# Bank-wise PSUM and a new order at the mixer output and at the halves' ends of a hybrid decoder block

## The chip, the cores and the metric

The kernel runs on the 8 cores of one Trainium2 chip. Each core computes one sequence of the batch; the cores share nothing but the weights' contents. The metric is the device time in microseconds (us) of the slowest core, as the median of several runs. All times below are us unless marked ns.

## The reference, cut to what matters

```python
D_MODEL, BATCH, SEQ, PLE_DIM, D_FF = 1024, 8, 2048, 256, 2816
ALPHA = 2.0 ** 0.25

def swiglu(x, w_in, w_out):
    gate, up = jnp.split(x @ w_in, 2, axis=-1)
    return (jax.nn.silu(gate) * up) @ w_out

def token_mixer(h, ...):
    cb, cc, ch, su, g_conv, g_ssm = jnp.split(h @ w_in, ...)   # 4 x 512, 2 x 1024 columns
    z = causal_depthwise_conv(cc * ch, conv_w, conv_b)
    y_conv = (cb * z) @ conv_w_out
    s = jax.nn.gelu(s5_scan(su, ...))                          # diagonal state space
    ga, gb = jnp.split(s @ w_glu, 2, axis=-1)
    merged = jax.nn.sigmoid(g_conv) * y_conv + jax.nn.sigmoid(g_ssm) * (ga * jax.nn.sigmoid(gb))
    return merged @ w_out

x = layer_norm(ALPHA * x + 0.5 * swiglu(x, ffn1_w_in, ffn1_w_out), ln1_g, ln1_b)
x = layer_norm(ALPHA * x + token_mixer(x, ...), ln2_g, ln2_b)
x = layer_norm(ALPHA * x + 0.5 * swiglu(x, ffn2_w_in, ffn2_w_out), ln3_g, ln3_b)
e = (p @ ple_w_in) * jax.nn.sigmoid(x @ ple_w_gate)
x = layer_norm(ALPHA * x + e, ln4_g, ln4_b)
```

Inputs and output are float32; x is (8, 2048, 1024). The matmuls run on bfloat16 copies.

## The kernel before

A core works through its sequence in two halves (m = 0, 1) of 1024 rows, eight tiles (s = 0 to 7) of 128 rows each. A half has four sublayers, each with a LayerNorm behind it: FFN 1 (stage st 0), mixer, FFN 2 (stage st 1), gated embedding. The residual X stays in SBUF as float32; XT is its transposed bfloat16 copy, which the next sublayer's matmuls read.

**One list sets the order of everything.** `psum_order()` returns the uses of PSUM in the order in which TensorE makes them. TensorE, ScalarE and VectorE each walk this list and emit their own part of every use, so the list is also the program order of these three engines; SyncE (loads of x, gains and biases, stores of the output) and GpSimd (weight loads, x_t, and the `pow` that makes a tile's 1/deviation) have programs of their own that wait for entries of the list. The entries are:

- `("f", m, st, f, th)`: an FFN unit, hidden block f for 512 rows th: 16 matmuls of 128x512 (line 551), gate in one bank and up in the next. ScalarE takes Silu of the gate into TMPA (L833), VectorE multiplies (L1186), which frees the banks. `UNITS` lists the units: f 0 to 3 with th 0, f 0 to 3 with th 1, then the others. The units of th 1 read tiles 4 to 7 of XT.
- `("o", m, st, s)`: FFN output tile s, 44 matmuls (L564). `("mo", m, s)`: mixer output tile s, 16 matmuls (L720).
- `("t", m, ln, s)`: eight transposes of tile s of X (L534) from a bfloat16 cast XB; one bank. ScalarE evacuates into XT (L773).
- `("pg", m, s)`, `("pe", m, s)`: gate (16 matmuls, L731) and embedding (4 matmuls, L743) of tile s. ScalarE takes the sigmoid (L913), VectorE multiplies (L1302) and runs the last LayerNorm.
- the mixer's: `cc` (two banks), `su`, `cb`, `ut`, `e` (two banks), `gx`, `gc`, `y` (two banks), `st`, `gs` (two banks), `ga`. `gx` is the first half of `gc` for blocks below PRE = 4, whose `gc` then needs one bank. Rotations and scans on VectorE stand behind each `e` (L1209) and behind some `gc`.

In the text t, o, pg and so on carry the tile's number: t7, o6, pg7.

**A LayerNorm tile.** VectorE sums `scal * x + psum` (L982, this frees the banks) and prepares (L1005); ScalarE squares X with an accumulator and throws the squares away, into XB (L787, `square`); VectorE forms the variance (L996); GpSimd raises to -0.5 (L440); VectorE applies gain and bias (L1017, `ln_out`). ScalarE then casts the tile into XB (L792, `cast`); XB has two buffers by parity of s. At `o` the ln_out follows its own sum; at `mo` and `pe` it follows the sum of the next tile (`behind`).

**PSUM before.** There are eight banks of 512 float32 per partition. Every use takes a pair, number `PSN[key] % 4`; the use n waits until the use n - 4 is freed (`s_free`, four semaphores).

**Order before.** At the mixer output: mo0, mo1, mo2, t0, mo3, t1, mo4, t2, ... mo7, t5, unit 0 of FFN 2, t6, units 1 and 2, t7, unit 3, unit 4. At the end of a half: ..., t4, pg2, pe2, pg3, pe3, o6, t5, pg4, pe4, o7, t6, pg5, pe5, pg6, pe6, (first half only: unit 0 of the next half), t7, pg7, pe7. The first unit of FFN 2 waits until t0 to t3 are evacuated, unit 4 for t4 to t7.

## Time and profile before

| | |
|---|---|
| median of 3 runs | 1525.35 (1525.04 to 1761.88) |
| profiled execution | 1523.42; span of the slowest core, core 0, 1522.2; the others 1517.2 to 1521.4 |
| TensorE busy | 1432.5, 94% of the span |
| VectorE, ScalarE, GpSimd busy | 716.0, 422.7, 150.9 |
| granted TensorE clock, mean | 0.980 of full speed on core 0 |
| output tiles o0 and o1 of FFN 2, half one | 9.66 each |
| start of o7, FFN 2, on TensorE in half one, half two | 736.73, 1473.37 |

The span runs from the first to the last instruction of a core. Busy time of TensorE counts overlapping matmuls once. PE is TensorE, DVE VectorE, ACT ScalarE, POOL GpSimd, SP SyncE. A time in brackets behind a row is the idle time of the engine before it, with the engine and line whose semaphore ended it. The clock is granted at two levels, full (2.4 GHz) and 0.50 (1.2 GHz).

### The profile page before, as it was taken

What the parts mean: (1) busy time and instruction counts of PE and PEld (TensorE: products, weight loads), DVE (VectorE), ACT (ScalarE), POOL (GpSimd) and SP (SyncE); (2) the same over time, 40 slices, a digit from 0 to 9 for tenths busy, and PEclk for the clock granted to TensorE, in tenths of its full rate; (3) what the DMA queues carried; (4) which work ended last, traced back from release to release, by engine and by line L of the source; (5) the groups of instructions that cost most, each with busy time, mean ns of one, the idle gap of its engine ahead of it and who ended that gap; (6) DMA issues with size and microseconds to landing.
All of it is one profiled execution on the core that took longest, in us unless ns stands there. A gap on an engine that the chain in (4) does not pass through costs nothing.

```text
span 1522.2 us, 20144 instructions; the slowest of 8 cores (1517.2 to 1522.2 us)
## 1 busy us (share of the span) xinstructions
PE 1432.5 (94%) x7136; PEld 661.5 (43%) x7136; DVE 716.0 (47%) x1180; ACT 422.7 (28%) x608; POOL 150.9 (10%) x212
## 2 busy tenths in 40 slices
PE   5998999999997999999979999999999899999993
PEld 2444444444443444444434444444444344444441
DVE  1687534387467222236741113436845742223576
ACT  2113223422225311124331111333232441111332
POOL 1100000000002010011220000000000210101111
PEclk9999999999899999999989999999989999999997
DMA  9885750324732588261458983012473319664111
GB/s 152 132 140 124 120 138 1 91 53 76 119 67 41 92 152 136 50 97 42 98 109 158 205 164 56 1 56 50 72 129 84 56 35 164 121 110 56 42 42 56
DMA packets 51377, 140.29 MB, mean 92 GB/s; under 512 B 19920, under 2 KB 28112, under 8 KB 46160
## 3 DMA queue, kind: packets, MB, share of 16 engines
q0 software_dynamic: 31712, 106.96, 43.1%
q1 hardware_dynamic: 19568, 32.03, 6.5%
q8 instruction: 61, 1.00, 0.3%
q14 instruction: 36, 0.29, 0.1%
HBM read 235.45 MB, written 10.49 MB: 162 GB/s over the span
## 4 chain that ended last, share of the span: by engine, by line
PE 78%; DVE 13%; issue 3%; ACT 2%; DMA 2%; POOL 1%; DVEq 0%; ACTq 0%; POOLq 0%
PE psall L551 33%; PE psall L564 17%; DVE arena L959 4%; PE psall L613 4%; PE psall L695 4%; PE psall L665 2%; DVE arena L982 2%; DVE arena L1005 2%; PE psall L720 2%; PE psall L663 2%; PE psall L601 2%; PE psall L700 2%; PE psall L708 2%; PE psall L649 2%; PE psall L731 2%
## 5 line engine op out<-in xcount | busy, mean ns | idle before, releaser
L551 PE MATMUL psall<-arena 128*128 128x512 bf16 x2816 | 613.6, 380 | 26.0 <-DMA arena<-ffn_w_in 18.4
L551 PEld LDWEIGHTS psall<-arena 128*128 128x128 bf16 x2816 | 275.1, 98 | 358.6 <-issue 31.8
L1186 DVE TENSOR_TENSOR arena<-arena,psall 128x512 bf16<-128x512 f32 x176 | 120.9, 687 | 403.0 <-ACT arena L833 387.5
L564 PE MATMUL psall<-arena 128*128 128x512 bf16 x1408 | 308.5, 379 | 0.4 <-ACT arena L913 0.4
L833 ACT ACTIVATE arena<-psall 128x512 f32<-128x512 f32 x176 | 105.0, 597 | 474.9 <-PE psall L551 430.3
L564 PEld LDWEIGHTS psall<-arena 128*128 128x128 bf16 x1408 | 136.9, 98 | 163.2 <-issue 1.3
L787 ACT ACTIVATE arena<-arena 128x1024 bf16<-128x1024 f32 (+1 forms) x64 | 67.6, 1057 | 232.2 <-DVE arena L982 225.5
L982 DVE SCALAR_TENSOR_TENSOR arena<-arena,psall 128x1024 f32<-128x1024 f32 x48 | 58.6, 1220 | 126.6 <-PE psall L564 116.1
L440 POOL TENSOR_TENSOR arena<-arena 128x1 f32<-128x1 f32 x64 | 69.7, 1090 | 403.3 <-DVE arena L996 403.3
L959 DVE TENSOR_TENSOR arena<-arena 128x16 f32<-128x16 f32 (+8 forms) x188 | 98.7, 525 | 20.7 <-ACT arena L828 2.8
L417 POOL DMA_DIRECT2D arena<-ffn_w_in x88 | 46.9, 539 | 477.5 <-PE psall L551 397.6
L1017 DVE SCALAR_TENSOR_TENSOR arena<-arena 128x1024 f32<-128x1024 f32 x64 | 82.0, 1284 | 25.8 <-POOL arena L440 24.4
L1005 DVE SCALAR_TENSOR_TENSOR arena<-arena 128x1024 f32<-128x1024 f32 x64 | 82.1, 1283 | 5.4 <-DVE arena L991 1.1
L731 PE MATMUL psall<-arena 128*128 128x512 bf16 x256 | 61.8, 398 | 20.9 <-ACT arena L773 20.9
L792 ACT ACTIVATE arena<-arena 128x1024 bf16<-128x1024 f32 x48 | 50.7, 1057 | 104.5 <-DVE arena L1017 104.5
L720 PE MATMUL psall<-arena 128*128 128x512 bf16 x256 | 60.6, 395 | 0.0
L695 PE MATMUL psall<-arena 128*128 128x512 bf16 x256 | 60.5, 379 | 0.0
L613 PE MATMUL psall<-arena 128*128 128x512 bf16 x256 | 56.6, 379 | 3.2 <-ACT arena L773 2.8
L904 ACT ACTIVATE arena<-psall 128x1024 f32<-128x1024 f32 x32 | 32.8, 1024 | 77.1 <-PE psall L700 74.4
L773 ACT ACTIVATE arena<-psall 128x1024 bf16<-128x1024 bf16 x48 | 48.3, 1006 | 0.0
L534 PE MATMUL psall<-arena 128*128 128x128 bf16 x384 | 29.2, 219 | 19.9 <-ACT arena L792 19.3
L731 PEld LDWEIGHTS psall<-arena 128*128 128x128 bf16 x256 | 25.3, 102 | 52.1 <-issue 27.6
(121 smaller groups left out, 975.2 us busy)
## 6 DMA issues: line engine op xcount, KB each, us to landing
arena<-ffn_w_in POOLq DMA_DIRECT2D x88, 512.0 KB, 10.9
arena<-ffn_w_out POOLq DMA_DIRECT2D x8, 1536.0 KB, 20.6
arena<-ffn_w_out POOLq DMA_DIRECT2D x8, 1280.0 KB, 18.2
arena<-x SPq DMA_DIRECT2D x16, 512.0 KB, 19.1
arena<-mix_w_g_ssm POOLq DMA_DIRECT2D x8, 1024.0 KB, 9.9
out<-arena SPq DMA_DIRECT2D x16, 512.0 KB, 2.7
arena<-mix_w_g_conv POOLq DMA_DIRECT2D x8, 768.0 KB, 7.3
arena<-x_t POOLq DMA_DIRECT2D x4, 1024.0 KB, 12.7
```

The lines of the kernel that those rows point to most:

```text
L551: ins = pe.matmul(bank(key, h), lhsT=w[:, k, 128 * h:128 * h + 128], rhs=XT[:, k, th * 512:(th + 1) * 512], start=k == 0, stop=k == 7)
L564: ins = pe.matmul(bank(key, h), lhsT=H[:, k, s * 128:(s + 1) * 128], rhs=WOUT[:, k, h * 512:(h + 1) * 512], start=k == 0, stop=k == NF - 1)
L613: ins = pe.matmul(bank(full_key, h), lhsT=w[:, k, c0:c0 + 128], rhs=XT[:, k, th * 512:(th + 1) * 512], start=k == 0, stop=k == 7)
L695: pe.matmul(b0, lhsT=wgs[:, k, :], rhs=XT[:, k, hs], start=k == 0, stop=k == 7)
L720: ins = pe.matmul(bank(key, h), lhsT=MG[:, k, s * 128:(s + 1) * 128], rhs=WMO[:, k, h * 512:(h + 1) * 512], start=k == 0, stop=k == 7)
L731: ins = pe.matmul(bank(key, hf), lhsT=XT[:, k, s * 128:(s + 1) * 128], rhs=WS8[sl[hf]][:, k, :], start=k == 0, stop=k == 7)
L833: act.activation(out=TMPA[u % 2], in_=bank(key, 0), func=AF.Silu).then_inc(s_silu, 1)
L959: chain(dve.tensor_tensor(o, a, b, op))
L982: ins = dve.scalar_tensor_tensor(out=x, in0=x, scalar=scal, in1=src, op0=ALU.mult, op1=ALU.add, accum_out=st[:, 0:1])
L1005: chain(dve.scalar_tensor_tensor(out=t, in0=x, scalar=st[:, 1:2], in1=gain, op0=ALU.add, op1=ALU.mult))
L1017: dve.scalar_tensor_tensor(out=x, in0=t, scalar=LNS[n % 2][:, 5:6], in1=bias, op0=ALU.mult, op1=ALU.add).then_inc(s_y, 1)
L1186: free(dve.tensor_tensor(H[:, f, th * 512:(th + 1) * 512], TMPA[u % 2], bank(key, 1), ALU.mult), key)
```

## The change

It does the following:

- **Banks.** `banks_of_uses()` walks the list and gives a use one bank or two, from a running place among the eight; a pair that would pass bank 7 starts at bank 0. A use waits for the last users of just its banks. There is one `s_free` semaphore per starting bank.
- **Mixer output.** The order becomes mo0 to mo3, t0, mo4, t1, mo5, t2, mo6, t3, mo7, unit 0, t4, unit 1, t5, unit 2, t6, unit 3, t7, unit 4. ScalarE squares tiles 3 to 6 behind the evacuations of t0 to t3, casts tile s + 2 behind these, and writes the squares to `JUNK`; the temporaries of this LayerNorm leave TMPA.
- **End of a half.** pg5 and pe5 come ahead of o7: o6, t5, pg4, pe4, pg5, pe5, o7, t6, pg6, pe6, (unit 0 of the next half), t7, pg7, pe7. ScalarE squares embedding tile 6 behind the evacuation of t7.
- **x_t of the second half**, rows th 1: three quarters are loaded behind pg6, the rest behind pg7.

```diff
@@ -67,8 +67,8 @@

 CCN = {k[1:]: i for i, k in enumerate([k for k in mixer_order() if k[0] == "cc"])}
 UNITS = [(f, th) for th in range(2) for f in range(4)] + [(f, th) for f in range(4, NF) for th in range(2)]
+AHEAD = 1
 UN = {u: i for i, u in enumerate(UNITS)}
-AHEAD = 1


 def psum_order():
@@ -97,13 +97,13 @@
                 out.append(("t", m, 1, 7))
         for s in range(8):
             out.append(("mo", m, s))
-            if s > 1:
-                out.append(("t", m, 2, s - 2))
+            if 3 <= s < 7:
+                out.append(("t", m, 2, s - 3))
         for i in range(len(UNITS)):
             unit(m, 1, i)
-            if i in (0, 2):
-                out.append(("t", m, 2, 6 + i // 2))
-        embed_at = {3: (0,), 4: (1,), 5: (2, 3), 6: (4,), 7: (5, 6)}
+            if i < 4:
+                out.append(("t", m, 2, 4 + i))
+        embed_at = {3: (0,), 4: (1,), 5: (2, 3), 6: (4, 5), 7: (6,)}
         for s in range(8):
             out.append(("o", m, 1, s))
             if s > 0:
@@ -117,6 +117,25 @@


 PSN = {k: i for i, k in enumerate(psum_order())}
+ONE_BANK = ("su", "cb", "ut", "st", "gx", "ga", "t")
+
+
+def banks_of_uses():
+
+
+    out, last, seen, b = {}, {}, [0] * 8, 0
+    for k in psum_order():
+        n = 1 if k[0] in ONE_BANK or k[0] == "gc" and k[2] < PRE else 2
+        if b + n > 8:
+            b = 0
+        out[k] = (b, seen[b], [p for p in {last[i]: 0 for i in range(b, b + n) if i in last}])
+        seen[b] += 1
+        last.update((i, k) for i in range(b, b + n))
+        b = (b + n) % 8
+    return out
+
+
+BANKS = banks_of_uses()


 def weight_order():
@@ -299,22 +318,23 @@
     GB4 = [HF[:, 6:22, 64 * i:64 * i + 64] for i in (2, 3)]
     EEp = [view(ZZ1o, F32, [16, 64]), HF[:, 6:22, 256:320]]
     T0 = view(TO, F32, [1024])
-    T_LN = [[T0, T0], [T0, view(R1o + 16 * KB, F32, [1024])], [T0, T0]]
+    JUNK = view(ZZ1o, BF16, [1024])
+    T_LN = [[T0, T0], [view(R1o + o * KB, F32, [1024]) for o in (16, 20)], [T0, T0]]
     PSALL = es.enter_context(nc.psum_tensor("psall", [128, 4096], F32))

     def bank(key, h=0):
-        b = 2 * (PSN[key] % 4) + h
+        b = BANKS[key][0] + h
         return PSALL[:, 512 * b:512 * b + 512]

     def pair(key):
-        b = 2 * (PSN[key] % 4)
+        b = BANKS[key][0]
         return PSALL[:, 512 * b:512 * b + 1024]

     def sem(name):
         return es.enter_context(nc.semaphore(name))

     s_full = sem("psum_full")
-    s_free = [sem("psum_free%d" % i) for i in range(4)]
+    s_free = [sem("psum_free%d" % i) for i in range(8)]
     s_x = [sem("x_loaded%d" % i) for i in range(8)]
     s_out = [sem("out_stored%d" % i) for i in range(8)]
     s_gb = sem("gb_loaded")
@@ -353,10 +373,10 @@
         eng.wait_ge(s_full, PSN[key] + 1)

     def free(ins, key):
-        ins.then_inc(s_free[PSN[key] % 4], 1)
+        ins.then_inc(s_free[BANKS[key][0]], 1)

     def wait_freed(eng, key):
-        eng.wait_ge(s_free[PSN[key] % 4], PSN[key] // 4 + 1)
+        eng.wait_ge(s_free[BANKS[key][0]], BANKS[key][1] + 1)

     x_v = x_d.rearrange("(m c s) d -> m c s d", m=2, s=8)
     o_v = out_d.rearrange("(m c s) d -> m c s d", m=2, s=8)
@@ -429,9 +449,9 @@
             a, b = WCH[ci]
             pool.dma_start(out=WOUT[:, a:b, :], in_=wo_d[st][:, a:b, :]).then_inc(s_wo[ci], 16)

-        def load_xt(m, th):
-            pool.dma_start(out=XT[:, :, th * 512:(th + 1) * 512],
-                           in_=xt_d[m, th].rearrange("p (k c) -> p k c", k=8)).then_inc(s_xt[th], 16)
+        def load_xt(m, th, a=0, b=512):
+            pool.dma_start(out=XT[:, :, th * 512 + a:th * 512 + b],
+                           in_=xt_d[m, th].rearrange("p (k c) -> p k c", k=8)[:, :, a:b]).then_inc(s_xt[th], 16)

         def rstd(m, ln, s):
             n = tile_no(m, ln, s)
@@ -503,9 +523,12 @@
                 if m == 0 and ln == 3 and s == 3:
                     full(pool, ("pg", 0, 3))
                     load_xt(1, 0)
+                if m == 0 and ln == 3 and s == 6:
+                    full(pool, ("pg", 0, 6))
+                    load_xt(1, 1, 0, 384)
                 if m == 0 and ln == 3 and s == 7:
                     full(pool, ("pg", 0, 7))
-                    load_xt(1, 1)
+                    load_xt(1, 1, 384, 512)
                     load_f(1, 0, 2)
                     load_f(1, 0, 3)
                 rstd(m, ln, s)
@@ -516,9 +539,8 @@

         def take(key):
             assert next(order) == key, key
-            n = PSN[key]
-            if n >= 4:
-                pe.wait_ge(s_free[n % 4], n // 4)
+            for p in BANKS[key][2]:
+                wait_freed(pe, p)

         def weights(key):
             i = WSLOT[key]
@@ -541,7 +563,7 @@
             if f % 2 == 1:
                 pe.wait_ge(s_wb[WSLOT[wkey]], 16 * (FWN[wkey] + 1))
             if f == 0 and st == 0:
-                pe.wait_ge(s_xt[th], 16 * (m + 1))
+                pe.wait_ge(s_xt[th], 16 * (m + 1) + 16 * m * th)
             if f == 0 and st == 1:
                 for i in range(4):
                     wait_freed(pe, ("t", m, 2, 4 * th + i))
@@ -591,7 +613,8 @@

         def mixer_use(m, key):
             kind, full_key = key[0], (key[0], m) + key[1:]
-            b0, b1 = bank(full_key, 0), bank(full_key, 1)
+            b0 = bank(full_key, 0)
+            b1 = bank(full_key, 1) if kind not in ONE_BANK and not (kind == "gc" and key[1] < PRE) else b0
             if kind == "su":
                 s = key[1]
                 w = WS8[weights(("su", m))]
@@ -779,9 +802,9 @@
                 act.wait_ge(s_z4, 8 * m + s + 1)
             else:
                 wait_freed(act, src_key)
-            if s >= 2 and l < 3:
+            if s >= 2 and l in (0, 2):
                 full(act, ("t", m, l + 1, s - 2))
-            x, unused = X[:, s, :], XB[s % 2]
+            x, unused = X[:, s, :], JUNK if l == 1 else XB[s % 2]
             if l == 3:
                 x, unused = x.rearrange("p (a b) -> p a b", a=16), EEp[s % 2]
             act.activation(out=unused, in_=x, func=AF.Square, accum_out=LNS[n % 2][:, 4:5]).then_inc(s_sq, 1)
@@ -836,7 +859,8 @@

         def mixer_use(m, key):
             kind, full_key = key[0], (key[0], m) + key[1:]
-            b0, b1 = bank(full_key, 0), bank(full_key, 1)
+            b0 = bank(full_key, 0)
+            b1 = bank(full_key, 1) if kind not in ONE_BANK and not (kind == "gc" and key[1] < PRE) else b0
             if kind == "su":
                 full(act, full_key)
                 free(act.activation(out=SU4[:, :, key[1], :], in_=b0.rearrange("p (g j) -> p g j", g=32),
@@ -927,19 +951,24 @@
             elif kind == "t":
                 m, ln, s = key[1:]
                 evac_t(m, ln, s)
-                if s < 7 and ln != 2 or s < 5:
+                if ln == 2:
+                    if s < 4:
+                        square(m, 1, s + 3, ("mo", m, s + 3))
+                    if s < 6:
+                        cast(m, 1, s + 2)
+                elif s < 7:
                     cast(m, ln - 1, s + 1)
-                elif s == 5:
-                    cast(m, 1, 6)
-                    cast(m, 1, 7)
+                elif ln == 3:
+                    square(m, 3, 6, None)
             elif kind == "mo":
                 m, s = key[1:]
-                square(m, 1, s, key)
-                if s == 1:
-                    cast(m, 1, 0)
+                if s < 3 or s == 7:
+                    square(m, 1, s, key)
+                if s in (1, 2):
+                    cast(m, 1, s - 1)
             elif kind == "pg":
                 gate(*key[1:])
-            elif kind == "pe":
+            elif kind == "pe" and key[2] != 6:
                 square(key[1], 3, key[2], None)
             elif kind != "tp":
                 mixer_use(key[1], (kind,) + key[2:])
@@ -1244,7 +1273,8 @@

         def mixer_use(m, key):
             kind, full_key = key[0], (key[0], m) + key[1:]
-            b0, b1 = bank(full_key, 0), bank(full_key, 1)
+            b0 = bank(full_key, 0)
+            b1 = bank(full_key, 1) if kind not in ONE_BANK and not (kind == "gc" and key[1] < PRE) else b0
             if kind == "cc":
                 ct, th = key[1:]
                 full(dve, full_key)
```

## Rows read from the trace of the kernel before

**Rows 1.** waits of TensorE: who waited for whom, us in total, times, longest

```profile
PE psall L731 <- ACT arena L773: 20.9, 4, 10.0
PE psall L534 <- ACT arena L792: 19.3, 12, 3.0
```

**Rows 2.** timeline of TensorE, mixer output, half one: start, us, what, [idle before <-releaser]

```profile
449.64 10.52 PE L720 MATMUL psall<-arena 128*128 128x512 bf16 x48
463.14 0.61 PE L534 MATMUL psall<-arena 128*128 128x128 bf16 x8 [2.98 <-ACT arena L792]
463.59 5.30 PE L720 MATMUL psall<-arena 128*128 128x512 bf16 x16
...
496.25 0.61 PE L534 MATMUL psall<-arena 128*128 128x128 bf16 x8 [1.17 <-ACT arena L792]
...
504.05 4.26 PE L551 MATMUL psall<-arena 128*128 128x512 bf16 x19
```

**Rows 3.** timeline of VectorE, mixer output, half one

```profile
456.95 1.22 DVE L982 SCALAR_TENSOR_TENSOR arena<-arena,psall 128x1024 f32<-128x1024 f32 x1
...
460.45 1.28 DVE L1017 SCALAR_TENSOR_TENSOR arena<-arena 128x1024 f32<-128x1024 f32 x1
...
461.65 1.21 DVE L982 SCALAR_TENSOR_TENSOR arena<-arena,psall 128x1024 f32<-128x1024 f32 x1
```

**Rows 4.** timeline of TensorE, mixer, both halves

```profile
340.61 7.03 PE L649 MATMUL psall<-arena 128*128 128x512 bf16 x24 [2.53 <-DVE arena L1261]
...
378.80 3.45 PE L665 MATMUL psall<-arena 128*128 128x512 bf16 x8
...
1115.62 3.42 PE L665 MATMUL psall<-arena 128*128 128x512 bf16 x8
```

**Rows 5.** timeline of TensorE, end of half one and start of half two

```profile
769.94 5.85 PE L731 MATMUL psall<-arena 128*128 128x512 bf16 x16 [8.30 <-ACT arena L773]
...
788.35 3.83 PE L551 MATMUL psall<-arena 128*128 128x512 bf16 x17 [1.33 <-DMA arena<-x_t]
```

**Rows 6.** busy time by stretch: length, each engine, granted clock, DMA share, GB/s

```profile
769.90:774.50 4.60, 4.56 (x11) 1.65 (x12) 0.49 (x1) 0.00 (x0) 0.00 (x0) 0.50 0.28 114
```

**Rows 7.** timeline of ScalarE: a cast, then square and evacuation, then t7's evacuation

```profile
461.83 1.06 ACT L792 ACTIVATE arena<-arena 128x1024 bf16<-128x1024 f32 x1 [2.42 <-DVE arena L1017]
...
735.97 1.06 ACT L787 ACTIVATE arena<-arena 128x1024 bf16<-128x1024 f32 x1 [4.21 <-DVE arena L982]
...
737.03 1.00 ACT L773 ACTIVATE arena<-psall 128x1024 bf16<-128x1024 bf16 x1
...
768.67 1.02 ACT L773 ACTIVATE arena<-psall 128x1024 bf16<-128x1024 bf16 x1
```

**Rows 8.** timeline of VectorE, mixer, both halves

```profile
348.69 0.69 DVE L1275 SCALAR_TENSOR_TENSOR arena<-arena,psall 128x512 f32<-128x512 f32 x1 [0.35 <-PE psall L665]
...
351.27 0.69 DVE L1275 SCALAR_TENSOR_TENSOR arena<-arena,psall 128x512 f32<-128x512 f32 x1 [0.17 <-PE psall L665]
...
375.26 1.28 DVE L1275 SCALAR_TENSOR_TENSOR arena<-arena,psall 128x512 f32<-128x512 f32 x2 [0.24 <-DVE arena L959]
...
1113.84 1.28 DVE L1275 SCALAR_TENSOR_TENSOR arena<-arena,psall 128x512 f32<-128x512 f32 x2 [0.24 <-DVE arena L959]
```

**Rows 9.** timeline of VectorE, ends of the halves

```profile
722.43 1.23 DVE L1302 TENSOR_TENSOR arena<-psall,arena 128x1024 f32<-128x1024 f32 x1 [2.17 <-ACT arena L913]
...
734.60 1.22 DVE L982 SCALAR_TENSOR_TENSOR arena<-arena,psall 128x1024 f32<-128x1024 f32 x1
...
739.88 1.28 DVE L1017 SCALAR_TENSOR_TENSOR arena<-arena 128x1024 f32<-128x1024 f32 x1 [0.51 <-POOL arena L440]
...
743.33 1.23 DVE L1302 TENSOR_TENSOR arena<-psall,arena 128x1024 f32<-128x1024 f32 x1 [2.17 <-ACT arena L913]
...
1511.49 1.23 DVE L1302 TENSOR_TENSOR arena<-psall,arena 128x1024 f32<-128x1024 f32 x1 [4.74 <-ACT arena L913]
```

**Rows 10.** DMA issues, 664 to 672: KB, us from issue to landing

```profile
arena<-p_t POOLq DMA_DIRECT2D x1, 512.0 KB, 6.3
```

## What I expect, and why

> Times are us in the first half of the sequence, profile of core 0, unless said; U0, U1, ... are the FFN units in the order of `UNITS`. A hole is idle time of TensorE (PE).
>
> **What bounds the kernel now.** I read the page first: PE is busy for 1432.5 of the span's 1522.2, so its holes and its time at half clock are all that a new order can win. The waits of PE name the largest: transposes behind the mixer output wait for ScalarE's (ACT's) casts, 19.3 in twelve waits, and `pg 7`, the last gate of a half, waits for the evacuation of t7, up to 10.0 [rows 1]. The timelines then say what stands behind each.
>
> *Mixer output.* The reader should see PE start mo0 at 449.64, stand still for 2.98 before t0 at 463.14, and reach U4 at 507.50 (504.05 and one unit) [rows 2]. A block of 16 matmuls takes 3.62 and starts the next after 3.45 (three in 10.52), a transpose 0.45: twelve and eight of them are 45, and the stretch is 57.86. On VectorE (DVE) one LayerNorm tile takes 4.70 (sums at 456.95 and 461.65), more than the 3.90 of a `mo` and a transpose: where nothing is late, DVE sets the pace [rows 3].
>
> *Mixer.* `gx 2,1` waits 2.53 for DVE's evacuation of `cb 3,0`, four uses back in PSUM [rows 4].
>
> *Ends of the halves.* PE stands 8.30 before pg7: ACT, in order, does square 6 and a Silu first. U4 of half two then waits 1.33 for x_t [rows 5].
>
> The granted clock falls from 2.4 to 1.2 GHz around such holes: 0.50 from 769.9 to 774.5 [rows 6]. There pg7 takes 5.85, not 3.62 (2.23 lost), and behind the 2.98 mo3 takes 5.30 (1.68 lost) [rows 2, 5].
>
> **Part 1, mixer output: 7.5 and 7.1.** t0 moves behind mo3. ACT squares tiles 3 to 6 behind the evacuations of t0 to t3, and its dump is no longer the transposes' input, so no square waits for a transpose. After a sum starts, an ln_out follows at 3.50 and the next sum 1.20 later [rows 3]. A cast starts 1.38 after its ln_out, the transpose 1.31 after the cast, PE goes on 1.27 after the start of an evacuation it needs [rows 2, 3, 5, 7].
> - Sum 1 at 456.95, then each 4.70, the last at 485.15. Can ACT hold this? Between two ln_outs it needs 1.38, then cast 1.06, evacuation 1.00 and square 1.06 [rows 3, 7], together 4.5, and some 0.3 for accumulator and variance, less 0.1 per overlap of instructions: 4.6 to 4.8. I take 4.70; there is no margin.
> - Casts 0 to 5 start at 461.83 and each 4.70 later, so transposes not before 463.14, 467.84, 472.54, 477.24.
> - PE: mo3 at 459.98 without a hole and at full clock, t0 463.43, mo4 463.87, t1 467.84 (hole 0.4), mo5, t2 472.54 (0.6), mo6, t3 477.24 (0.6), mo7 477.69 to 481.3.
> - U0 needs t3 evacuated. That stands behind cast 4 (480.63) on ACT: 481.6, so U0 starts at 482.9, hole 1.5. Then t4 486.3, U1, t5, U2, t6 494.1, U3, t7 498.0.
> - ln_outs 6 and 7 come at 488.65 and 490.4, casts 6 and 7 by 494: t6 and t7 wait for nothing. Silu's table load falls on ACT at 488 behind square 7 and holds up neither.
> - U4 follows t7 directly and needs its evacuation: 498.7 + 1.3 = 500.0, a hole of 1.5 that a unit covered before.
>
> 507.50 - 500.0 = 7.5. The second half has 0.4 less to win (all twelve waits 19.3, the first six, of which first and last are shown, 9.84 [rows 1, 2]).
>
> **Part 2, one-bank uses: 3.6 and 1.0.** `gx 2,1` follows `gx 1,1` in its bank and starts at 337.9; the 1.7 at half clock behind the hole goes too, so PE is 4.4 ahead at `gc 0`. DVE is next. It was 0.2 late there for PE and does its four `gc` in 2.5 instead of 348.69 to 351.96: 1.0 gained, and from there it is full up to `gc 7` [rows 8]. `gc 2,0` lies in a bank of `gc 7,0`, free at 375.26 + 0.69 - 1.0 = 374.95; PE takes it at 375.1, not 378.80: 3.7, I keep 3.6 [rows 4, 8]. In the second half DVE waits for nothing to speak of; `gc 7,0` is free at 1113.84 + 0.69, so `gc 2,0` moves from 1115.62 to 1114.6: 1.0 [rows 4, 8]. Bounds: 0, if DVE keeps all, and 4.4 + 2.5. The half clock among the small `y` matmuls I leave as it is.
>
> Edits at nothing: the other holes of the mixer wait for data, not banks; pairs on odd banks are read by the same instructions; of more waits per `take`, o0 with 22 extra ones takes 9.66 like o1. Where a pair skips bank 7 it may wait three uses back, in FFN units 7 us, long freed.
>
> **Part 3, ends of the halves: 4.75 and 4.45, less the clock.** Tile 5's embedding comes before o7.
> - pg4 ends at 736.0 as before. pg5 needs t5 evacuated (at 737.03): 738.3. pe5 needs pg4's bank: 743.4. o7 needs pe4's, freed by the product that starts at 743.33: 744.7 to 754.4, t6 to 754.8 [rows 5, 7, 9].
> - DVE's order embed 4, embed 5, sum o7 is what it did with 2, 3 and o6, 722.43 to 734.60, 12.17. So sum o7 starts at 743.33 + 12.17 = 755.50; o7 is in time by 1.1 [rows 9].
> - On ACT t6's evacuation stands behind the square of o7, 2.43 after the sum: 757.93; pg6 starts at 759.2. **This is a new hole of 4.4** [rows 7, 9]; the 8.30 before pg7 goes.
> - Then pg6, pe6, U0 of half two to 767.1, t7 to 767.6. ACT has done gate 6, table load and Silu, square 6 now stands behind: evacuation 767.7, pg7 768.95. To U4 it is 3.45 + 0.86 + 3 x 3.45 = 14.65 (`pe` is 4 matmuls): 783.6 instead of 788.35, 4.75.
> - This counts on x_t: three quarters are issued behind pg6, one behind pg7, in 1024 pieces of 256 bytes, with 11 to go. p_t moves 2048 such pieces and lands after 6.3 [rows 10]. On POOL's queue the new wait for pg6 stands ahead of the rstd of tile 6, whose variance is later still; the two weight blocks and the rstd of tile 7 behind the second piece come no later than now.
> - Second half, no U0 there, times less 736.64 (o7 starts at 736.73 and 1473.37): cast of o7 at 755.50 + 5.28 + 1.38 = 762.16, t7 763.5, evacuation 764.2, pg7 765.45 to 769.07, its product in DVE behind gate 7 at 770.4, against 1511.49 - 736.64 = 774.85: 4.45. The 10.7 behind that product stay [rows 7, 9].
> - The clock: 4.4 of idle time lies between 2.98 (1.68 lost behind it) and 8.30 (2.23) [rows 2, 5]. I take 1.7 for each end, nearest to the first; 0 and 2.2 are the bounds. 3.05 and 2.75 are left.
>
> A rule speaks against the split of x_t. "DMA: Bandwidth & Descriptors" of the Trainium skill (Specifications) puts the smallest transfer at line rate at 512 bytes, with a read-modify-write below. If by that a 256-byte piece cost as much as one of today's 1 KB pieces, the last quarter would land as long behind pg7 as all of x_t does now, the wait of 1.3 would stay, and the sum would be 23.6. The p_t row speaks for less.
>
> **Sum.** 7.5 + 7.1 + 3.6 + 1.0 + 3.05 + 2.75 = 25.0. Profiled span 1522.2 to 1497.2. That run took 1523.42, 1.93 below the median of 1525.35, which goes to 1500.3, 1.6% down.
>
> **Rivals.** Within 2%, about what a measurement of this kernel can tell from no change, is 1494.8 to 1555.9.
> - *ACT sets the pace of the mixer output.* 0.3 more per tile makes U0 and U4 1.8 later in both halves; with DVE keeping half of part 2: 25.0 - 3.6 - 2.3 = 19.1, 1506. For: no margin in a loop of three engines. Against: each hand-over is a row.
> - *The ends give nothing.* If o7 is 3 later than I count (margin 1.1), sum o7 slips 2, and with 2.2 for the clock both ends give 1 together: 20.2, 1505.
> - *The clock stays up:* no fall at the ends (+3.4), one fewer in each `y` stretch (+1.7 each): 31.8, 1493.5. Against: it fell around 2.98.
> - *Slower: it stays low through the mixer output.* PE now works 3.9 in each 4.7. If that is too thin from mo3 to U3 (34.6 of work), PE needs 69.2 and U4 comes at 529.2, 21.7 later than before, 43 in both halves; with 10.5 won elsewhere, 1558. It decides where a third of the 34.6 runs low, since 47.5 are there now. Against: the holes from 475 to 496 are larger than the new ones, and only mo3 was slow [rows 2].
> - *It does not do what it says:* without part 3, 1506; without part 2, 1505.
>
> **How the numbers follow.** Forecast 0.49; slow ACT 0.18; ends nothing 0.12; one part undone 0.09; clock up 0.08; slower 0.04. The range takes in the first four, with the forecast's own reach of 1497 (no clock lost) to 1504: 1495 to 1509. Faster by over 2%: the clock rival and a rest of the forecast, 0.10. Slower by over 2%: 0.03. Within: 0.87.
>
> **What would show it.** Mixer output: mo0 to U4 50.4, sums 4.7 apart, holes of 1.5 before U0 and U4, mo3 at full clock. Mixer: no hole before `gx 2,1`, `gc 2,0` waiting for DVE. Ends: a hole of 4.4 before pg6 with square o7 and the evacuation behind it, 1.3 before pg7, none for x_t. I am wrong if sums come 5 or more apart, if o7 is late for DVE, or if the clock falls elsewhere.

## The result, and the profile after

| | before | after |
|---|---|---|
| median of the runs | 1526.33 | 1506.08 |
| ratio, 95% interval | | 0.9867 (0.9845 to 0.9890) |
| profiled execution, span of its slowest core | 1523.42, 1522.2 (core 0) | 1506.03, 1505.0 (core 2) |
| spans of the other cores | 1517.2 to 1521.4 | 1500.3 to 1504.9 |

The change made the kernel 1.3% faster: 20.3 of 1525, by the interval 17 to 24. The forecast gain was 25.0, and the time lies inside the range, 5.8 above the value. Of these, 4.7 are missing gain, one fifth of the forecast's, and the rest is the start: it counted from 1525.35, and with one more run the median of before is 1526.33. In some executions the cores of a die have a lower clock and take longer; they are left out of all ratios and of the times of e1_banks and e2_mo. The two profiled executions are 17.4 apart. The profile says where the gain is missing.

Rows of after are of core 0, whose trace has all matmuls (span 1503.5), unless said. Lines moved: FFN L573, output L586, transposes L556, `mo` and `pe` L743 and L766, `pg` L754, the evacuation of a transposed tile L796, casts L815, squares L810; on VectorE the LayerNorm's sums L1011 and ln_out L1046; sigmoid L937, Silu L856; `y` L699 and L701, second part of `gc` L688.

**Mixer output, TensorE's timeline of half one** (start, us, what, idle before and its releaser), against [rows 2]:

```profile
459.56 0.61 PE L556 MATMUL psall<-arena 128*128 128x128 bf16 x8
460.01 3.62 PE L743 MATMUL psall<-arena 128*128 128x512 bf16 x16
463.94 0.61 PE L556 MATMUL psall<-arena 128*128 128x128 bf16 x8 [0.31 <-ACT arena L815]
...
468.97 0.61 PE L556 MATMUL psall<-arena 128*128 128x128 bf16 x8 [0.97 <-ACT arena L815]
...
473.65 0.61 PE L556 MATMUL psall<-arena 128*128 128x128 bf16 x8 [0.62 <-ACT arena L815]
...
479.24 3.61 PE L573 MATMUL psall<-arena 128*128 128x512 bf16 x16 [1.53 <-ACT arena L796]
```

The holes in front of t1, t2 and t3 are 0.31, 0.97 and 0.62, where the forecast had 0.4, 0.6 and 0.6, and U0 waits 1.53, where it had 1.5. What sets this pace is VectorE. Its timeline has the sums of tiles 3 to 7 (against [rows 3]):

```profile
462.45 1.21 DVE L1011 SCALAR_TENSOR_TENSOR arena<-arena,psall 128x1024 f32<-128x1024 f32 x1
...
467.48 1.21 DVE L1011 SCALAR_TENSOR_TENSOR arena<-arena,psall 128x1024 f32<-128x1024 f32 x1
...
472.16 1.21 DVE L1011 SCALAR_TENSOR_TENSOR arena<-arena,psall 128x1024 f32<-128x1024 f32 x1
...
476.84 1.21 DVE L1011 SCALAR_TENSOR_TENSOR arena<-arena,psall 128x1024 f32<-128x1024 f32 x1
...
481.52 1.21 DVE L1011 SCALAR_TENSOR_TENSOR arena<-arena,psall 128x1024 f32<-128x1024 f32 x1
```

The last four start 4.68 apart; once, between tiles 3 and 4, it was 5.03. ScalarE keeps up: the casts between 462 and 482 each stand behind 1.7 to 2.4 of idle time, in which it waits for VectorE's ln_out, as here that of tile 4:

```profile
477.02 1.06 ACT L815 ACTIVATE arena<-arena 128x1024 bf16<-128x1024 f32 x1 [1.67 <-DVE arena L1046]
```

The busy time by stretch, for mo0 to U4 and for the end of half one from the first hole to the first units of half two, shows the clock in the column behind the engines, which is 1.00 in the first and 0.94 in the second:

```profile
444.30:495.10 50.80, 47.27 (x264) 22.68 (x262) 38.50 (x64) 27.76 (x37) 12.21 (x12) 1.00 0.34 63
716.00:770.00 54.00, 43.77 (x206) 19.36 (x204) 33.24 (x50) 18.87 (x25) 15.78 (x16) 0.94 0.49 95
```

**Waits of TensorE** (who for whom, total, times, longest), against [rows 1]:

```profile
PE psall L754 <- ACT arena L796: 14.9, 6, 4.4
PE psall L573 <- ACT arena L796: 6.3, 4, 1.6
...
PE psall L556 <- ACT arena L815: 3.5, 6, 1.0
```

The wait of transposes for casts fell from 19.3 to 3.5, and the longest wait of a `pg` from 10.0 to 4.4.

**The end of half one, TensorE**, against [rows 5], and under the dots the same place in half two:

```profile
733.75 9.66 PE L586 MATMUL psall<-arena 128*128 128x512 bf16 x44 [0.30 <-DVE arena L1332]
743.24 0.61 PE L556 MATMUL psall<-arena 128*128 128x128 bf16 x8
748.23 6.44 PE L754 MATMUL psall<-arena 128*128 128x512 bf16 x16 [4.38 <-ACT arena L796]
...
762.12 3.61 PE L754 MATMUL psall<-arena 128*128 128x512 bf16 x16 [2.69 <-ACT arena L796]
765.57 1.03 PE L766 MATMUL psall<-arena 128*128 128x512 bf16 x4
766.44 15.92 PE L573 MATMUL psall<-arena 128*128 128x512 bf16 x73
...
1478.46 6.55 PE L754 MATMUL psall<-arena 128*128 128x512 bf16 x16 [4.38 <-ACT arena L796]
...
1487.80 3.61 PE L754 MATMUL psall<-arena 128*128 128x512 bf16 x16 [1.48 <-ACT arena L796]
```

pg6 (748.23, 1478.46) stands behind the forecast hole of 4.4, and then takes 6.44 and 6.55 where a block takes 3.62 at full clock. pg7 waits 2.69 in half one, not the forecast 1.3. U1 starts at 766.44 and runs on without a wait for x_t. ScalarE's timeline, half one, shows why pg7 waits:

```profile
745.92 1.06 ACT L810 ACTIVATE arena<-arena 128x1024 bf16<-128x1024 f32 x1 [4.21 <-DVE arena L1011]
...
746.97 1.00 ACT L796 ACTIVATE arena<-psall 128x1024 bf16<-128x1024 bf16 x1
...
754.88 1.02 ACT L937 ACTIVATE arena<-psall 128x1024 f32<-128x1024 f32 x1 [2.60 <-PE psall L754]
759.07 1.28 ACT L856 ACT_TABLE_LOAD   x1 [3.17 <-PE psall L573]
760.36 0.60 ACT L856 ACTIVATE arena<-psall 128x512 f32<-128x512 f32 x1
760.85 1.02 ACT L796 ACTIVATE arena<-psall 128x1024 bf16<-128x1024 bf16 x1
```

The table load of Silu has been free to run since the gate of tile 6 ended (at 755.90), but it stands behind its Silu's wait and starts only when U0 is full, at 759.07; the evacuation of t7 at 760.85 queues behind both. The page "ScalarE: Activation LUTs" of the Trainium skill (What ACT_TABLE_LOAD costs) has 1283 ns for a load; the row agrees. The page adds a drain of about 1380 ns for a switch; here Silu starts right behind the load, at 760.36.

x_t's two pieces in the DMA issues (KB, us from issue to landing):

```profile
arena<-x_t POOLq DMA_DIRECT2D x1, 768.0 KB, 8.1
arena<-x_t POOLq DMA_DIRECT2D x1, 256.0 KB, 4.3
```

The last quarter, 1024 pieces of 256 bytes, lands 4.3 after its issue. Before, the whole block of 1 MB took 11.7 on this core and 9.0 to 11.9 over all. By the rule cited ahead, from "DMA: Bandwidth & Descriptors" of the Trainium skill (Specifications), the quarter could have cost as much as the whole; the row is far below that, and the wait of 1.3 is gone.

**The `y` stretch.** Busy time by stretch on core 1 from y0 to st0, half two, of before:

```profile
1104.00:1124.80 20.80, 20.80 (x114) 9.07 (x113) 6.77 (x13) 6.22 (x10) 1.06 (x2) 0.68 0.83 152
```

and of after, with a window of half one, from 2.9 behind y0 on, under the dots:

```profile
1097.50:1120.20 22.70, 22.65 (x111) 9.40 (x112) 8.52 (x15) 6.81 (x11) 1.05 (x2) 0.56 0.83 140
...
370.00:390.00 20.00, 20.00 (x91) 7.98 (x91) 5.73 (x13) 5.62 (x9) 0.54 (x1) 0.50 0.92 146
```

The granted clock of the stretch is 0.68 before and 0.56 after; in the last window it is at the lower level all through. TensorE is busy in nearly all of the three. In after's timeline of half one a pair of `y` matmuls of core 1 takes 0.28 at the upper level and 0.39 at the lower:

```profile
369.20 0.28 PE L701 MATMUL psall<-arena 64*128 64x128 bf16 x2
...
370.06 0.39 PE L701 MATMUL psall<-arena 64*128 64x128 bf16 x2
...
386.59 0.39 PE L701 MATMUL psall<-arena 64*128 64x128 bf16 x2
```

This is the second place where gain is missing; the ends above miss more.

### The profile page after: what moved, and what is told of

It reads as the page before. It is cut to its first block, busy times and chain, and to the rows that moved or that the text cites. A ratio compares the mean times of both kernels' runs of the same rounds, so it can differ in the third digit from the quotient of the medians.

```text
span 1505.0 us, 20105 instructions; the slowest of 8 cores (1500.3 to 1505.0 us)
## 1 busy us (share of the span) xinstructions
PE 1424.2 (95%) x6996; PEld 661.3 (44%) x7136; DVE 714.5 (47%) x1180; ACT 421.5 (28%) x608; POOL 151.9 (10%) x213
## 4 chain that ended last, share of the span: by engine, by line
PE 74%; DVE 15%; issue 5%; ACT 2%; DMA 2%; POOL 1%; DVEq 1%; ACTq 0%; POOLq 0%
PE psall L573 34%; PE psall L586 18%; DVE arena L988 5%; PE psall L636 4%; PE psall L718 4%; PE psall L754 2%; DVE arena L1011 2%; DVE arena L1034 2%; DMA arena<-x_t 2%; PE psall L723 2%; PE psall L624 2%; PE psall L731 2%; PE psall L643 1%; PE psall L701 1%; DVE arena L1215 1%
## 5 line engine op out<-in xcount | busy, mean ns | idle before, releaser
L573 PE MATMUL psall<-arena 128*128 128x512 bf16 x2758 | 609.5, 380 | 32.8 <-DMA arena<-ffn_w_in 18.6
L573 PEld LDWEIGHTS psall<-arena 128*128 128x128 bf16 x2816 | 274.6, 98 | 361.3 <-issue 34.6
L586 PE MATMUL psall<-arena 128*128 128x512 bf16 x1378 | 305.2, 379 | 2.4 <-DVE arena L1332 0.6
L856 ACT ACTIVATE arena<-psall 128x512 f32<-128x512 f32 x176 | 105.0, 597 | 471.4 <-PE psall L573 426.8
L586 PEld LDWEIGHTS psall<-arena 128*128 128x128 bf16 x1408 | 136.9, 98 | 163.8 <-issue 2.2
L810 ACT ACTIVATE arena<-arena 128x1024 bf16<-128x1024 f32 (+1 forms) x64 | 67.6, 1056 | 215.3 <-DVE arena L1011 215.0
L1011 DVE SCALAR_TENSOR_TENSOR arena<-arena,psall 128x1024 f32<-128x1024 f32 x48 | 58.5, 1218 | 118.3 <-PE psall L586 116.1
L988 DVE TENSOR_TENSOR arena<-arena 128x16 f32<-128x16 f32 (+8 forms) x188 | 98.6, 525 | 20.6 <-ACT arena L851 2.8
L1046 DVE SCALAR_TENSOR_TENSOR arena<-arena 128x1024 f32<-128x1024 f32 x64 | 82.0, 1284 | 25.7 <-POOL arena L460 24.4
L1034 DVE SCALAR_TENSOR_TENSOR arena<-arena 128x1024 f32<-128x1024 f32 x64 | 82.1, 1283 | 5.4 <-DVE arena L1020 1.1
L815 ACT ACTIVATE arena<-arena 128x1024 bf16<-128x1024 f32 x48 | 50.8, 1057 | 109.1 <-DVE arena L1046 109.1
L754 PE MATMUL psall<-arena 128*128 128x512 bf16 x248 | 62.6, 406 | 15.6 <-ACT arena L796 15.2
L718 PE MATMUL psall<-arena 128*128 128x512 bf16 x252 | 59.9, 379 | 0.2
L636 PE MATMUL psall<-arena 128*128 128x512 bf16 x248 | 55.5, 379 | 3.7 <-ACT arena L796 3.0
L743 PE MATMUL psall<-arena 128*128 128x512 bf16 x248 | 56.5, 379 | 0.4
L928 ACT ACTIVATE arena<-psall 128x1024 f32<-128x1024 f32 x32 | 32.8, 1024 | 76.9 <-PE psall L723 74.2
L796 ACT ACTIVATE arena<-psall 128x1024 bf16<-128x1024 bf16 x48 | 48.4, 1008 | 0.2 <-PE psall L556 0.2
L754 PEld LDWEIGHTS psall<-arena 128*128 128x128 bf16 x256 | 25.6, 103 | 47.8 <-issue 24.2
L1320 DVE SCALAR_TENSOR_TENSOR arena<-arena,psall 128x512 f32<-128x512 f32 x32 | 22.0, 687 | 39.1 <-ACT arena L928 39.1
## 6 DMA issues: line engine op xcount, KB each, us to landing
arena<-ffn_w_out POOLq DMA_DIRECT2D x8, 1536.0 KB, 20.9
arena<-x SPq DMA_DIRECT2D x16, 512.0 KB, 19.3
```

What stands on the lines that cost most here:

```text
L573: ins = pe.matmul(bank(key, h), lhsT=w[:, k, 128 * h:128 * h + 128], rhs=XT[:, k, th * 512:(th + 1) * 512], start=k == 0, stop=k == 7)
L586: ins = pe.matmul(bank(key, h), lhsT=H[:, k, s * 128:(s + 1) * 128], rhs=WOUT[:, k, h * 512:(h + 1) * 512], start=k == 0, stop=k == NF - 1)
L636: ins = pe.matmul(bank(full_key, h), lhsT=w[:, k, c0:c0 + 128], rhs=XT[:, k, th * 512:(th + 1) * 512], start=k == 0, stop=k == 7)
L718: pe.matmul(b0, lhsT=wgs[:, k, :], rhs=XT[:, k, hs], start=k == 0, stop=k == 7)
L754: ins = pe.matmul(bank(key, hf), lhsT=XT[:, k, s * 128:(s + 1) * 128], rhs=WS8[sl[hf]][:, k, :], start=k == 0, stop=k == 7)
L856: act.activation(out=TMPA[u % 2], in_=bank(key, 0), func=AF.Silu).then_inc(s_silu, 1)
```

## The experiments

To compare kernels I cut each core's TensorE time into stretches, from the start of the first weight load of one use to that of another. The table has medians of the eight cores, half one / half two; half two's last column runs from o0 of FFN 2 to the end of the span. The ratio is to the kernel before on the same chip.

| kernel | ratio (95%) | gx 2,0 to y0 | y0 to st0 | mo0 to U4 | o6 to U4 | o0 to end |
|---|---|---|---|---|---|---|
| before | 1 | 35.2 / 33.7 | 19.3 / 20.8 | 57.0 / 57.5 | 64.6 | 140.1 |
| after | 0.9867 (0.9845-0.9890) | 31.9 / 31.9 | 20.7 / 22.7 | 50.9 / 50.7 | 65.0 | 138.8 |
| e1_banks | 0.9978 (0.9967-0.9988) | 32.0 / 32.0 | 20.6 / 20.9 | 57.8 / 55.8 | 64.9 | 141.3 |
| e2_mo | none; 1515.5 against 1524.1 | 35.0 / 33.7 | 20.8 / 20.7 | 52.7 / 52.7 | 64.5 | 140.9 |
| e3_ends | 0.9985 (0.9975-0.9995) | 35.3 / 33.7 | 20.8 / 20.8 | 57.9 / 57.5 | 64.9 | 138.7 |
| e4_pairs | 0.9927 (0.9903-0.9951) | 35.2 / 35.3 | 20.2 / 20.7 | 52.7 / 52.7 | 65.8 | 137.7 |
| e9_no_ends | 0.9885 (0.9867-0.9903) | 31.9 / 32.0 | 20.6 / 20.6 | 50.9 / 50.7 | 66.0 | 140.4 |
| e10_gc_pairs | 0.9889 (0.9872-0.9907) | 34.6 / 35.4 | 19.7 / 19.7 | 50.9 / 50.7 | 65.1 | 138.6 |
| e5_t6_first | 0.9832 (0.9814-0.9849) | 32.0 / 32.0 | 20.6 / 19.1 | 50.9 / 50.7 | 60.9 | 137.5 |
| e6_t6_silu | 0.9823 (0.9805-0.9840) | 32.0 / 32.0 | 21.0 / 22.2 | 50.9 / 50.7 | 58.9 | 137.4 |
| e7_y_last | 0.9923 (0.9906-0.9941) | 39.0 / 39.0 | 17.5 / 17.5 | 50.9 / 50.7 | 65.2 | 137.7 |
| e8_best | 0.9882 (0.9864-0.9900) | 39.0 / 39.0 | 17.5 / 17.5 | 50.9 / 50.7 | 58.9 | 138.4 |
| e11_silu_y_mid | 0.9806 (0.9789-0.9824) | 32.0 / 32.0 | 18.7 / 18.8 | 50.9 / 50.7 | 58.9 | 138.3 |

e2_mo has no ratio and two times, both 1515.5; e4_pairs' ratio rests on two as well, and the table has six of its cores. Where two ratios are compared below, their intervals together leave 3 to 5 to either side, and the stretches are the finer measure.

### One part at a time

**e1_banks**: banks as after; the list's order, ScalarE's order and x_t as before.

```diff
-            if 3 <= s < 7:
-                out.append(("t", m, 2, s - 3))
+            if s > 1:
+                out.append(("t", m, 2, s - 2))
...
-        embed_at = {3: (0,), 4: (1,), 5: (2, 3), 6: (4, 5), 7: (6,)}
+        embed_at = {3: (0,), 4: (1,), 5: (2, 3), 6: (4,), 7: (5, 6)}
```

> Bank-wise PSUM alone, with the orders of before. Theory (the gain of the banks is given back as half clock in the y stretch, because TensorE enters it 2 to 3.5 us earlier, ahead of VectorE): gx 2,1 without a hole, y0 earlier by 3.5 and 2.0 us in the two halves, the half clock in the y stretch 17 to 20 us long instead of 10 to 14, and the whole within 1.5 us of before (1525 to 1527). Rival (the long half clock comes from something else, the banks gain what was forecast): 4.6 us faster, about 1521.5, with the y stretch at 19.4 to 21 us from y0 to st0 as before.

Measured 1520.56, 3.4 less than before by the ratio, 1.6 to 5.0 by its interval. The total is near the rival's and outside the theory's 1525 to 1527, but some of the exchange is there: y0 comes 3.2 and 1.7 earlier, and the stretch from y0 to st0 gives back 1.3 and 0.1 of it. The new mapping of banks also makes half two's mixer output 1.7 shorter and its end 1.2 longer; where exactly I did not follow.

**e2_mo**: the new mixer output with pairs and old ends. Its list has the `-` lines of the first hunk above and the `+` line of the second, and `n = 2` for every use.

> The mixer output's new order alone, with pairs of banks and the halves' ends of before. Both theories: 14 us faster (7.0 in each half from mo0 to U4), about 1512. The theory on the clock expects the y stretch as before (19.4 to 21 us), since nothing ahead of it changes; the rival, that the long half clock comes and goes by itself or comes from elsewhere in the change, expects stretches of 23 here too, at least in the second half, and then only 10 to 12 us faster.

Measured 1515.5, 8.6 less, where both theories had 14. The `y` stretches stay at 20.8 and 20.7, as the theory on the clock has it. The stretch from mo0 is 52.7, not 50.9, and TensorE's timeline of half one on core 0 has a wait that after has not:

```profile
490.62 3.40 PE L570 MATMUL psall<-arena 128*128 128x512 bf16 x15 [1.84 <-DVE arena L1210]
```

Unit 2 waits for VectorE's multiplication of unit 0 (L1210 here). Each transposed tile takes a whole pair in this kernel, so with t4 and t5 between them unit 2 lands on unit 0's banks, and the multiplication stands behind the late LayerNorm tiles. With one bank for a tile it does not. So 1.8 per half of what I had put down to the order is the banks'.

**e3_ends**: pairs, old mixer output (the first hunk above), new ends.

```diff
-        n = 1 if k[0] in ONE_BANK or k[0] == "gc" and k[2] < PRE else 2
+        n = 2
```

> The halves' ends alone (tile 5's embedding ahead of o7, square 6 behind the evacuation of t7, x_t in two pieces), pairs of banks, the mixer output of before. Theory (new hole of 4.4 us before pg6, then 2.8 us lost at half clock, and the table load that waits with the Silu): about 0.6 us in half one and 1.4 in half two, 2 us faster in all, 1524. Rival (the ends are worth the forecast 5.8 and the loss sits elsewhere): 1520.5.

Measured 1522.05 against 1524.14, 2.3 less by the ratio, and 3.8 at most by its interval: the two ends are worth this, not the forecast 5.8. By the medians of the cores all of it is in half two (1.4), and half one's end is no shorter, 64.9 against 64.6; the section on the forecast has the reason.

**e4_pairs**: the full change with the line of e3_ends, so everything but the banks.

> The whole change without bank-wise PSUM: every use takes a pair. Theory: the 14.0 of the mixer output and some 2 of the ends, 16 us faster, 1510, that is 4 behind the full change only if the banks won 4; if the y stretch takes back what the banks win, this kernel is within 2 us of the full one plus what the holes at gx 2,1 cost the first half. Rival (banks won the forecast 4.6): 1510 to 1511 against 1506.

Measured 11.1 less than before, where the full change has 20.3: by the ratios the banks are worth 9 inside the change, with 5 to either side by the intervals, and not the 3.4 that they are worth alone. The table has nearly 8 and says why: 1.8 and 2.0 in the mixer outputs, 3.3 and 3.4 in the approaches to y0 (the hole before `gx 2,1` and the low clock behind it, in both halves now), less 0.5 and 2.0 in the `y` stretches; the ends nearly cancel, 0.8 less and 1.1 more.

**e9_no_ends**: the full change without part 3.

> The full change without part 3 (halves' ends as before, banks and mixer output changed). Theory: the ends are worth 0.8 + 1.3 in the full change, as the two traces show, since 2.9 at half clock and a Silu table load take back what the order wins; so this kernel takes 2.1 more than the full change: 1508. Rival, the forecast's own price of 3.05 + 2.75: 1512.

Ratio 0.9885, 2.7 above the full change, which by the intervals alone would not rule out the forecast's own price; the stretches do, with 1.0 in half one and 1.6 in half two. e3_ends' ratio has 2.3: as near as these can tell, the ends are worth the same with and without the rest.

### The ends

**e5_t6_first**: the full change, but ScalarE evacuates t6 ahead of the square of o7.

```diff
-                square(m, 2 * st, s, key)
+                if (st, s) != (1, 7):
+                    square(m, 2 * st, s, key)
...
                 evac_t(m, ln, s)
+                if (ln, s) == (3, 6):
+                    square(m, 2, 7, ("o", m, 1, 7))
```

> The full change, and ScalarE evacuates t6 ahead of the square of o7. Theory (the hole of 4.4 us before pg6 and the half clock behind it come only from t6's evacuation standing behind that square, which waits for VectorE): hole before pg6 1.3, pg6 3.6 instead of 6.5, pg7 about 6 us earlier in half one and 3 in half two, where the cast of o7 now holds t7; 9 us faster than the full change, about 1496. Rival (VectorE bounds the ends, and an earlier pg6 only moves the hole to pg7): less than 2 us faster.

1498.77, 5.3 less than the full change by the ratios, between the theory's 9 and the rival's 2; by the stretches 4.1 in half one and 1.3 in half two. TensorE's timeline, half one:

```profile
744.77 3.61 PE L754 MATMUL psall<-arena 128*128 128x512 bf16 x16 [1.37 <-ACT arena L796]
...
756.06 5.08 PE L754 MATMUL psall<-arena 128*128 128x512 bf16 x15 [2.91 <-ACT arena L796]
```

The hole before pg6 is 1.37 instead of 4.38, and pg6 takes 3.61. But now pg7 runs in part at the lower clock. One of its sixteen matmuls is missing from this trace; core 1 has all, with a hole of 2.69 and 5.30 for pg7, 1.7 over full clock. In the full change pg7 stood behind the same 2.69 and took 3.61. Part of the cost of the clock moved to the next hole, and it is not the length of that hole that decides it.

**e6_t6_silu**: e5 with Silu of half two's first unit behind the evacuation of t7.

```diff
             if kind == "f":
-                ffn_unit(*key[1:])
+                if key != ("f", 1, 0, 0, 0):
+                    ffn_unit(*key[1:])
...
                 elif ln == 3:
+                    if m == 0:
+                        ffn_unit(1, 0, 0, 0)
                     square(m, 3, 6, None)
```

> As the previous one, and the Silu of the next half's first unit, with its table load, stands behind the evacuation of t7. Theory (the table load waits with its Silu until the unit is full and then delays t7's evacuation): the hole before pg7 in half one falls from 2.7 to about 1.4 us, 1.3 us faster than the previous kernel, about 1495. Rival (the load could be hidden, the 2.7 has another cause): no difference.

1497.71. TensorE's timeline, half one:

```profile
745.92 3.61 PE L754 MATMUL psall<-arena 128*128 128x512 bf16 x16 [1.37 <-ACT arena L796]
...
755.88 3.40 PE L754 MATMUL psall<-arena 128*128 128x512 bf16 x15 [1.59 <-ACT arena L796]
```

Both `pg` now run at full clock (on core 1, whose trace has all sixteen matmuls of pg7, its hole is 1.37), and o6 to U4 is 58.9, 6.1 shorter than in the full change. That the total moved only 1.1 from e5 is the `y` stretch again: 22.2 in half two of this run, 19.1 in that of e5.

### The `y` stretch

**e7_y_last**: the full change with gc 2 and gc 3 ahead of all `y`.

```diff
-    out += gx(2) + ... + gc(7) + [("y", 0), ("y", 1)] + gc(2)
-    out += [("y", 2), ("y", 3)]
-    out += gc(3) + [("st", kt) for kt in range(4)]
+    out += gx(2) + ... + gc(7) + gc(2)
+    out += gc(3) + [("y", 0), ("y", 1), ("y", 2), ("y", 3)] + [("st", kt) for kt in range(4)]
```

> The full change, with the conv parts gc 2 and gc 3 ahead of all four y. Theory (the half clock is drawn by the small y matmuls and costs most on the large gc matmuls between them): from the end of gc 7 to st0 18.5 to 20 us instead of 21 to 23, no hole before y0, 2 to 5 us faster than the full change, 1500 to 1503. Rival (half clock of the same length falls on what follows, gs, instead): within 1 us of the full change.

1512.74, 0.6% slower than the full change, so both theories fell. TensorE's timeline, half one:

```profile
375.28 0.22 PE L698 MATMUL psall<-arena 128*128 128x128 bf16 x1 [3.42 <-DVE arena L1304]
```

y0 waits 3.42 for VectorE, which has the gc of two more blocks to do first, and st0 to mo0 is 58.4 and 58.2 where it was 57.3: the low clock goes on into `gs`. The stretch from gx 2,0 to st0, which holds the same work in both, takes 56.5, against 52.6 and 54.6 in the full change.

**e8_best**: e6 and e7 together.

> All three edits together. If the two theories hold and the edits are independent: 10 us from the ends and 2 to 5 from the y stretch, 1490 to 1493, 2.1 to 2.3 per cent below the kernel before. By the rivals 1501 to 1505.

1506.50. The end of half one keeps all its gain (58.9), half two's less of it (138.4, where e6 has 137.4), and e7's loss stands beside it unchanged. The parts nearly add up, and the expectation fell with e7.

**e10_gc_pairs**: the full change, only `gc` back in pairs.

```diff
-        n = 1 if k[0] in ONE_BANK or k[0] == "gc" and k[2] < PRE else 2
+        n = 1 if k[0] in ONE_BANK else 2
```

> The full change, but gc takes a pair of banks again; gx, st, t and the others keep one. The hole before gx 2,1 stays away, the one before gc 2,0 (2.5 to 3) should come back. Theory: what gc's single banks win before gc 2,0 is lost at half clock among y, gc and st (y0 to st0 20.7 to 22.7); with the hole back the stretch is 20.6 to 20.9 in all cores, so the kernel takes as long as the full change, 1504 to 1507. Rival: gc's banks are worth 3 in half one and 1 in half two whatever the clock does: 1510.

Ratio 0.9889, 3.4 above the full change with intervals as wide; by the stretches some 2. Neither theory has it. The hole came back at another place than expected, before gc 4,0. TensorE's timeline of core 1, half one:

```profile
347.82 3.02 PE L686 MATMUL psall<-arena 128*128 128x512 bf16 x8 [2.70 <-DVE arena L1305]
```

y0 comes 2.7 and 3.5 later than in the full change, and y0 to st0 is 1.0 and 3.0 shorter. This is the exchange itself: time won before y0 is lost again behind it, nearly all of it in half two and a third in half one.

**e11_silu_y_mid**: e6 with gc 3 ahead of y2 and y3.

```diff
-    out += gx(2) + ... + gc(7) + [("y", 0), ("y", 1)] + gc(2)
+    out += gx(2) + ... + gc(7) + [("y", 0), ("y", 1)] + gc(2) + gc(3)
     out += [("y", 2), ("y", 3)]
-    out += gc(3) + [("st", kt) for kt in range(4)]
+    out += [("st", kt) for kt in range(4)]
```

> e6 (t6's evacuation first, Silu behind t7's) with gc 3 moved ahead of y2 and y3 only: y0, y1, gc 2, gc 3, y2, y3. Theory: the clock stays down among small matmuls whatever the order of the blocks; gc 3 ahead of y2 makes nothing wait since its banks are freed before, and y0 to st0 stays 20.6 to 22.7: 1496 to 1500. Rival: two large blocks between the y pairs let the clock rise between them, 3 to 5 less per half: 1490 to 1492. Against both: gc 3 waits for VectorE's gc 2, as y0 waited in e7, and the time goes over 1502.

1495.54, ratio 0.9806: 1.9% below before and 0.6% below the full change, the lowest time of the study. By the ratios it is 2.6 below e6, within what their intervals leave open; the stretches from y0 to st0 are 2.3 and 3.4 shorter than in e6. That is at the lower edge of the rival's 3 to 5 per half, and the rival has the mechanism. Busy time by stretch from y0 to st0, half two of core 1, for e6:

```profile
1090.20:1112.90 22.70, 22.70 (x112) 9.39 (x113) 8.46 (x15) 6.76 (x11) 1.05 (x2) 0.56 0.85 140
```

and for e11:

```profile
1088.60:1107.30 18.70, 18.66 (x112) 8.70 (x112) 9.20 (x16) 5.72 (x9) 1.58 (x3) 0.77 0.92 154
```

With the same matmuls the clock is 0.77 instead of 0.56 and the stretch 4.0 shorter. In TensorE's timeline of e11, core 0, half one, the two `gc` blocks and what is before and behind them:

```profile
374.01 0.39 PE L701 MATMUL psall<-arena 64*128 64x128 bf16 x2
374.33 5.35 PE L688 MATMUL psall<-arena 128*128 128x512 bf16 x16
379.67 0.28 PE L701 MATMUL psall<-arena 64*128 64x128 bf16 x2
```

The `y` ahead of them run at the lower level and those behind at the upper. In the full change one block of eight stands there, and on the cores that lose most the `y` behind it stay at 0.39. In 16 stretches of e11 (eight cores, two halves) y0 to st0 is 18.6 to 18.8 in 15 and 19.7 in one, where the full change has 19.1 to 22.8. 1 to 2 of it are lost again later: st0 to mo0 is 59.2 and 58.2, against 57.3.

## Why the forecast was off by a fifth

By core 0, whose spans are 1522.24 and 1503.53, the 18.7 gained are 6.97 and 6.82 at the mixer output, 3.5 and -1.3 in part 2, 0.8 and 1.4 at the ends, and 0.5 ahead of all of it, where the order is unchanged and only the banks differ.

- **Part 1, mixer output, 7.5 and 7.1: right.** Measured 6.97 and 6.82. The steps hold one by one: sums 4.68 apart but for one 5.03, the holes 1.5 before U0 and U4, mo3 at full clock, mo0 to U4 50.9 where 50.4 was said. What missed is whose gain it is: 1.8 of each needs the single banks (e2_mo), so a kernel "without part 2" loses 9 by the ratios and nearly 8 by the stretches, not the 4.6 of the forecast (e4_pairs).
- **Part 2, 3.6 and 1.0.** The two waits went as described: `gx 2,1` has no hole and gc 2,0 starts at 374.69, against 378.80 in [rows 4]. The step that failed is the sentence "The half clock among the small `y` matmuls I leave as it is". From y0 to st0 core 0 kept 20.6 in half one but went from 19.6 to 22.7 in half two, and cores 1, 2 and 7 went from 19.2 to 22.7 in half one as well. So half two lost 1.3 instead of winning 1.0, and of half one's 3.6 these three, of the four cores that end last, kept nothing. I read [rows 4, 8] for waits alone; a window over the same stretch on several cores (core 1, half two: 0.68, in the section above) would have shown that the time there hangs on the clock and differs by 1.7 between cores already.
- **Part 3, 4.75 and 4.45 less 1.7 each.** The order does what was worked out: the hole before pg6 is 4.38 (forecast 4.4), sum o7 stands 12.17 behind the product of tile 4, x_t is in time. Two terms were mis-sized. The clock took 2.82 and 2.93 behind that hole (6.44 and 6.55 less 3.62), beyond the bound of 2.2 that I took from the 8.30 of [rows 5]: how long the hole is did not bound what is lost behind it. Over the eight cores 2.6 to 2.9 were lost there in half one, and in half two 2.8 to 2.9 on six and 1.3 on two. And the table load, 1.28, was put ahead of the wait for U0 but runs behind it: 2.69 before pg7, not 1.3. In half two, with no Silu there, that wait is 1.48. Measured 0.8 and 1.4. The price was also read off one core. Before, o6 to U4 took 65.5 to 66.1 in half one on cores 0, 3, 4 and 6, but 63.6 to 63.7 on the other four: pg7 lost 1.7 there, not 2.1 to 2.4, and U4 did not wait for x_t. After, it takes 64.8 to 65.2 on all eight, so four cores won 0.5 to 1.3 and four lost 1.4 to 1.5. e3_ends and e9_no_ends, 2.3 and 2.7 by the ratios, agree that the ends are worth less than half of the forecast; e5 and e6 take both causes away in half one and win 6.1 there; in half two the low clock only moves from pg6 to pg7, and 1.3 to 1.4 are won.
- **The rivals.** "The ends give nothing" (1505) is nearest to the measured 1506.1 and half right: little came, but from the clock and the table, not from o7, which was in time. "ACT sets the pace" is refuted by the sums 4.68 apart, "the clock stays up" by pg6, and "slower" by the 1.00 over the whole mixer output.

Summed over the terms: 0.8 short at the mixer output, 2.4 in part 2, 3.6 at the ends, 0.5 to the other side ahead of them. That is 6.3 on core 0.

What stays open is what decides at y0 when the clock falls. With y0 and y1 ahead of gc 2 and gc 3 it falls 2.2 to 6.6 behind y0, in e7 and e8 between 1.3 ahead of y0 and 1.8 behind it, and y0 to st0 takes 16.7 to 22.8 over all runs. In the kernels whose uses all go in pairs it was never over 20.9, with the single banks it is over 21 in 11 of the 16 stretches of after and 6 of 16 of e1_banks. e10 and e11 show that holes before it and the number of large matmuls in its middle change it; they do not show by which rule.

## What to carry to other kernels

Read the granted clock of every stretch that a change touches, on several cores, before a wait there is priced: a wait removed ahead of a stretch of small matmuls can come back in it as half clock. Put an evacuation for which TensorE waits ahead of squares and of activations that need another table, and count the table load behind the wait of its activation. Price parts that share banks together, since here the single banks were worth 8 to 9 in company and 3.4 alone. Read a hole and what follows it on every core before its price goes into a sum: here the same end took 63.6 to 66.1.

## What was not expected of the hardware

- The same matmuls from y0 to st0, with hardly a hole among them, took 19.1 to 22.7 on the eight cores of one run (after, half one). Two blocks of 128x512 matmuls in their middle instead of one made that 18.6 to 19.7 (e11).
- A hole of 4.38 cost 2.82 at half clock behind it on core 0 and 2.6 to 2.9 over all cores of after in half one, more than the 1.7 to 2.4 behind one of 8.3 before; in half two it cost 1.3 on two cores and 2.8 to 2.9 on six. Holes of 1.37 cost nothing in half one of e6. One of 2.69 cost 1.7 in e5 and nothing in after, at the same place.
- A table load starts with the wait of its activation: idle from 755.90 to 759.07, then 1.28.
